# A two-layer attention, conv and pooling step on 8 cores: the units of the static schedule in another order, and the rope tables and norm weights requested later

### Which function is being tuned?

```python
def _layer(x, mod, norm_g, w_in, q_g, k_g, conv_w, conv_b, pool_w, pool_scale, w_out, angs, ctx_k, ctx_v):
    shift, scl, gate = jnp.split(mod, 3, axis=-1)
    xn = _rmsnorm(x, norm_g) * (1 + scl) + shift
    q, k, v, z_a, h_c, b_c, c_c, z_c, u_p, z_p = jnp.split(xn @ w_in, SPLIT_IDX, axis=-1)
    q = _rmsnorm(q.reshape(B, n, 8, 64), q_g); k = _rmsnorm(k.reshape(B, n, 2, 64), k_g)
    ...
    q = _apply_rope(q, angs)
    k_all = concatenate([_apply_rope(k, angs), ctx_k]); v_all = concatenate([v, ctx_v])
    attn = _attend(q, k_all, v_all) * jax.nn.silu(z_a)
    conv = b_c * _short_conv(c_c * h_c, conv_w, conv_b) * jax.nn.silu(z_c)
    pool = _pool_mix(u_p, pool_w, pool_scale) * jax.nn.silu(z_p)
    return x + gate * (concatenate([attn, conv, pool]) @ w_out), k, v

# D_MODEL 1024, DEPTH 2, in_w 2816; mod = silu(c) @ w_ada[l] + b_ada[l], w_ada[l] is 1024 x 3072
# latents: 4 x 2048 rows, with rotary; context: 16 x 256 rows, without; final rmsnorm on both
```

### What was edited?

The load of the norm weights and of the rope tables of K0[0], K0[1], S0[0] and K0[2] is no longer issued before the first list but at WQ, around the load of the query columns. The units of PROGRAM stand in another order, in the first list as well as in the others; the same units are done. In the first list MT 0,0 comes behind MA 0,2, S of both key groups and Y of K0[0] come sooner, RM of K0[1] and K0[0] and the loads at N K0[1],0 come before KV K0[1], and KV K0[0],1 comes behind KV K0[1],1. r1_free names one more event for the same buffer. The hunks of the other lists are left out here; they permute units in the same manner, with small changes of the idle markers.

```diff
@@ -260,79 +260,79 @@
 QE = query_units(S0[3])
 QP = {t: query_units(t, [("KT", t)]) for t in (P0, P1)}
 PROGRAM = [
-    (None, [("WQ", 0), ("MA", 0, 0, 0), ("MA", 0, 0, 1), ("MT", 0, 0), ("MA", 0, 1, 0), ("S", K0[0]), ("MA", 0, 1, 1), ("S", K0[1]), ("MA", 0, 2, 0),
-        ("XE", K0[0]), ("MA", 0, 2, 1), ("MA", 0, 3, 0), ("Y", K0[0]), ("MT", 0, 1), ("MA", 0, 3, 1), ("MT", 0, 2), ("N", K0[0], 0), ("MT", 0, 3),
-        ("N", K0[0], 1), ("Y", K0[1]), ("N", K0[0], 2), ("N", K0[0], 3), ("KV", K0[0], 0), ("KV", K0[0], 1), ("KX", K0[0]), ("RM", K0[0]),
-        ("N", K0[1], 0), ("N", K0[1], 2), ("N", K0[1], 1), ("N", K0[1], 3), ("XE", K0[1]), ("KX", K0[1]), ("KV", K0[1], 0), ("WF", 0),
-        ("KV", K0[1], 1), ("KT", K0[0]), ("RM", K0[1]), ("KC", K0[0]), ("RL", K0[3]), ("KC", K0[1]), ("Q", S0[0], 0), ("KT", K0[1]), ("RM", S0[0]),
-        ("Q", S0[0], 1), ("QC", S0[0], 0), ("Z", S0[0], 0), ("Z", S0[0], 1), ("QC", S0[0], 1), ("Z", S0[0], 2), ("QT", S0[0], 0), ("Q", S0[0], 2),
-        ("QT", S0[0], 1), ("Z", S0[0], 3), ("Q", S0[0], 3), ("QC", S0[0], 2), ("QC", S0[0], 3), ("S", K0[2]), ("QT", S0[0], 2), ("QT", S0[0], 3),
-        ("S", K0[3])]),
-    (S0[0], [("N", K0[2], 0), ("Y", K0[2]), ("RL", S0[1]), ("XE", K0[2]), ("N", K0[2], 1), ("N", K0[2], 2), ("N", K0[2], 3), ("KV", K0[2], 0),
...
+    (None, [("MA", 0, 0, 0), ("WQ", 0), ("S", K0[0]), ("S", K0[1]), ("MA", 0, 0, 1), ("MA", 0, 1, 0), ("MA", 0, 1, 1), ("MA", 0, 2, 0),
+        ("MA", 0, 2, 1), ("MT", 0, 0), ("MT", 0, 1), ("Y", K0[0]), ("MA", 0, 3, 0), ("XE", K0[0]), ("MA", 0, 3, 1), ("N", K0[0], 0), ("MT", 0, 2),
+        ("MT", 0, 3), ("N", K0[0], 2), ("N", K0[0], 1), ("N", K0[0], 3), ("Y", K0[1]), ("KX", K0[0]), ("N", K0[1], 0), ("N", K0[1], 1),
+        ("KV", K0[0], 0), ("N", K0[1], 2), ("N", K0[1], 3), ("RM", K0[1]), ("RM", K0[0]), ("KV", K0[1], 0), ("WF", 0), ("KX", K0[1]), ("XE", K0[1]),
+        ("KV", K0[1], 1), ("KV", K0[0], 1), ("KC", K0[0]), ("KC", K0[1]), ("KT", K0[0]), ("Q", S0[0], 0), ("KT", K0[1]), ("Q", S0[0], 1),
+        ("RM", S0[0]), ("QC", S0[0], 0), ("QC", S0[0], 1), ("Z", S0[0], 0), ("Z", S0[0], 1), ("RL", K0[3]), ("Z", S0[0], 2), ("Q", S0[0], 2),
+        ("QT", S0[0], 0), ("Z", S0[0], 3), ("QT", S0[0], 1), ("Q", S0[0], 3), ("QC", S0[0], 2), ("QC", S0[0], 3), ("S", K0[2]), ("QT", S0[0], 2),
+        ("S", K0[3]), ("QT", S0[0], 3), ("RL", S0[1]), ("Y", K0[2])]),
+    (S0[0], [("N", K0[2], 0), ("N", K0[2], 1), ("N", K0[2], 2), ("N", K0[2], 3), ("KV", K0[2], 0), ("XE", K0[2]), ("Y", K0[3]), ("KV", K0[2], 1),
...
@@ -556,7 +556,7 @@
             k, s = R1_ORDER[i - 1]
             if k == "Z":
                 return [("dve_ga", s, 3)]
-            return [("acc", s, "n", 3)] if k == "Y" else [("dve_mix", s, 6), ("dve_mix", s, 7), ("pool_mix", s, 0), ("pool_mix", s, 1)]
+            return [("acc", s, "n", 2), ("acc", s, "n", 3)] if k == "Y" else [("dve_mix", s, 6), ("dve_mix", s, 7), ("pool_mix", s, 0), ("pool_mix", s, 1)]
 
         R2_ORDER = [u for u in uses(("KC", "QC", "f")) if u[0] in ("KC", "QC") or u[2:] == ("u0",)]
 
@@ -1765,7 +1765,12 @@
                     weights_in(u[1], ("Q", QO, KO), ("Z", ZAO, HCO), ("F", HCO, IN_W))
                 elif kind == "WQ":
                     wait(("pe_ma", 0, 3, 0))
+                    gains_in(0)
+                    rope_load(K0[0])
+                    rope_load(K0[1])
                     weights_in(0, ("Q", QO, KO))
+                    rope_load(S0[0])
+                    rope_load(K0[2])
                 elif kind == "WF":
                     weights_in(0, ("Z", ZAO, HCO), ("F", HCO, IN_W))
                 elif kind == "W2":
@@ -1779,9 +1784,6 @@
             e.wait_ge(*at("pool_half"))
             e.dma_start(out=identb[:], in_=ident_d).then_inc(*up("d_ident"))
             e.dma_start(out=pwb[:], in_=pwm_d).then_inc(*up("d_pwm"))
-            for t in K0[0:3] + [S0[0]]:
-                rope_load(t)
-            gains_in(0)
             weights_in(0, ("K", KO, ZAO))
             for a, plan in PROGRAM:
                 if a:
```

More of the change, by code:

```diff
@@ L271 @@
-    (S0[0], [("N", K0[2], 0), ("Y", K0[2]), ("RL", S0[1]), ("XE", K0[2]), ("N", K0[2], 1), ("N", K0[2], 2), ("N", K0[2], 3), ("KV", K0[2], 0),
[L272 to L287, removed]
-        ("f", P0, "c0"), ("f", P0, "h1"), ("f", P0, "c1"), ("PO", P0, 1), ("f", P0, "zc0"), ("f", P0, "b0"), ("PO", P0, 0), ("f", P0, "zc1"),
[L289 to L313, removed]
-        ("MT", 1, 5), ("Z", S1[0], 2), ("QT", S1[0], 2), ("QT", S1[0], 3)]),
@@ L315 @@
-    (S1[0], [("AT", S0[3], 3), ("Z", S1[0], 3), ("O", S0[3], 0, 0), ("O", S0[3], 0, 1), ("O", S0[3], 1, 0), ("O", S0[3], 1, 1), ("O", S0[3], 2, 0),
-        ("S", K1[3], 0), ("O", S0[3], 2, 1), ("S", K1[3], 1), ("O", S0[3], 3, 0), ("RL", K1[3]), ("S", K1[3], 2), ("O", S0[3], 3, 1), ("idle", 11),
-        ("Y", K1[3]), ("idle", 2), ("S", K1[3], 3), ("XE", K1[3]), ("W2",), ("idle", 9), ("N", K1[3], 0), ("N", K1[3], 1), ("N", K1[3], 2),
-        ("N", K1[3], 3), ("KV", K1[3], 0), ("RM", K1[3]), ("KV", K1[3], 1), ("RL", S1[1]), ("f", S1[0], "zp1"), ("f", S1[0], "zp0"), ("XH", S1[0]),
-        ("KC", K1[3]), ("f", S1[0], "u1"), ("H", S1[0]), ("KT", K1[3]), ("f", S1[0], "u0"), ("idle", 2), ("f", S1[0], "h0"), ("f", S1[0], "c0"),
-        ("f", S1[0], "h1"), ("f", S1[0], "c1"), ("PO", S1[0], 1), ("f", S1[0], "zc0"), ("f", S1[0], "b0"), ("PO", S1[0], 0), ("RM", S1[1]),
-        ("S", P1), ("f", S1[0], "zc1"), ("f", S1[0], "b1"), ("by", 40), ("XH", S1[1]), ("Q", S1[1], 0), ("Z", S1[1], 0), ("H", S1[1]),
-        ("QC", S1[1], 0), ("Q", S1[1], 1), ("QC", S1[1], 1), ("Z", S1[1], 1), ("QT", S1[1], 0), ("Z", S1[1], 2), ("Q", S1[1], 2), ("QT", S1[1], 1),
-        ("Q", S1[1], 3), ("QC", S1[1], 2), ("idle", 8), ("QC", S1[1], 3), ("Z", S1[1], 3), ("QT", S1[1], 2), ("QT", S1[1], 3), ("Y", P1)]),
@@ L324 @@
-    (S1[1], [("N", P1, 0), ("N", P1, 2), ("N", P1, 1), ("N", P1, 3), ("AT", S1[0], 1), ("KV", P1, 0), ("KV", P1, 1), ("KC", P1), ("Q", P1, 0),
-        ("Z", P1, 0), ("O", S1[0], 0, 0), ("O", S1[0], 0, 1), ("O", S1[0], 1, 0), ("KT", P1), ("Z", P1, 1), ("Q", P1, 1), ("O", S1[0], 1, 1),
-        ("QC", P1, 0), ("F", S1[0], 0), ("Z", P1, 2), ("O", S1[0], 2, 0), ("O", S1[0], 2, 1), ("QT", P1, 0), ("QC", P1, 1), ("F", S1[0], 1),
-        ("O", S1[0], 3, 0), ("Q", P1, 2), ("O", S1[0], 3, 1), ("F", S1[0], 2), ("Z", P1, 3), ("QT", P1, 1), ("F", S1[0], 3), ("Q", P1, 3),
-        ("QC", P1, 2), ("f", P1, "zp1"), ("f", P1, "zp0"), ("f", P1, "u1"), ("QC", P1, 3), ("QT", P1, 2), ("f", P1, "u0"), ("QT", P1, 3),
-        ("f", P1, "h0"), ("f", P1, "c0"), ("idle", 4), ("f", P1, "h1"), ("f", P1, "c1"), ("PO", P1, 1), ("f", P1, "zc0"), ("f", P1, "b0"),
-        ("PO", P1, 0), ("f", P1, "zc1"), ("f", P1, "b1"), ("by", 40), ("f", S1[1], "zp1"), ("f", S1[1], "zp0"), ("f", S1[1], "u1"), ("by", 51),
-        ("f", S1[1], "u0"), ("O", P1, 0, 0), ("O", P1, 0, 1), ("O", P1, 1, 0), ("O", P1, 1, 1), ("O", P1, 2, 0), ("F", P1, 0), ("O", P1, 2, 1),
-        ("O", P1, 3, 0), ("O", P1, 3, 1), ("f", S1[1], "h0"), ("f", S1[1], "c0"), ("f", S1[1], "h1"), ("f", S1[1], "c1"), ("F", P1, 2),
-        ("PO", S1[1], 1), ("F", P1, 3), ("f", S1[1], "zc0"), ("F", P1, 1), ("f", S1[1], "b0"), ("PO", S1[1], 0), ("f", S1[1], "zc1"),
-        ("f", S1[1], "b1"), ("OA", S1[1], 0, 0), ("OA", S1[1], 0, 1), ("OA", S1[1], 1, 0), ("OA", S1[1], 1, 1)]),
@@ L335 @@
-    (None, [("OA", S1[1], 2, 0), ("OA", S1[1], 2, 1), ("OA", S1[1], 3, 0), ("AT", S1[1], 3), ("O", S1[1], 0, 0), ("O", S1[1], 0, 1),
+    (None, [("MA", 0, 0, 0), ("WQ", 0), ("S", K0[0]), ("S", K0[1]), ("MA", 0, 0, 1), ("MA", 0, 1, 0), ("MA", 0, 1, 1), ("MA", 0, 2, 0),
[6 more added lines that the diff above has]
+        ("S", K0[3]), ("QT", S0[0], 3), ("RL", S0[1]), ("Y", K0[2])]),
@@ new lines @@
+    (S0[0], [("N", K0[2], 0), ("N", K0[2], 1), ("N", K0[2], 2), ("N", K0[2], 3), ("KV", K0[2], 0), ("XE", K0[2]), ("Y", K0[3]), ("KV", K0[2], 1),
+        ("N", K0[3], 0), ("idle", 4), ("N", K0[3], 1), ("N", K0[3], 2), ("N", K0[3], 3), ("XE", K0[3]), ("RM", K0[2]), ("KV", K0[3], 0),
+        ("RM", K0[3]), ("XH", S0[0]), ("KC", K0[2]), ("CK", 0), ("RM", S0[1]), ("H", S0[0]), ("KT", K0[2]), ("KV", K0[3], 1), ("f", S0[0], "zp1"),
+        ("KC", K0[3]), ("f", S0[0], "zp0"), ("f", S0[0], "u1"), ("KT", K0[3]), ("by", 26), ("f", S0[0], "u0"), ("f", S0[0], "h0"),
+        ("f", S0[0], "c0"), ("XH", S0[1]), ("f", S0[0], "h1"), ("f", S0[0], "c1"), ("PO", S0[0], 1), ("f", S0[0], "zc0"), ("f", S0[0], "b0"),
+        ("PO", S0[0], 0), ("f", S0[0], "zc1"), ("idle", 4), ("f", S0[0], "b1"), ("Y", S0[1]), ("MA", 0, 4, 0), ("H", S0[1]), ("idle", 8),
+        ("N", S0[1], 0), ("N", S0[1], 1), ("MA", 0, 4, 1), ("N", S0[1], 2), ("N", S0[1], 3), ("Q", S0[1], 0), ("Q", S0[1], 1), ("Z", S0[1], 0),
+        ("QC", S0[1], 0), ("Z", S0[1], 1), ("Z", S0[1], 2), ("MT", 0, 4), ("QC", S0[1], 1), ("idle", 8), ("QT", S0[1], 0), ("idle", 2),
```

(36 more changed lines are left out.)

21 lines of the change are left out of this document (added).

### What does the profiler show before the change?

The page is one execution under the profiler, slowest core; times in us unless marked ns, Lnnn a source line. Parts: engine busy times, 40 slices in busy tenths (PEclk is TensorE's granted clock), DMA queues, the critical chain, the costliest instruction groups (busy, mean ns, idle before and its releaser), DMA issues.

```text
span 1086.4 us, 20840 instructions; the slowest of 8 cores (1076.4 to 1086.4 us)
## 1 busy us (share of the span) xinstructions
PE 877.5 (81%) x7932; PEld 426.9 (39%) x7932; DVE 545.0 (50%) x964; ACT 630.8 (58%) x792; POOL 351.7 (32%) x407
## 2 busy tenths in 40 slices
PE   2375589898799899979888686868978869998983
...
POOL 2026423143043325323320253331343322532424
PEclk9997799989899999999999598896999989999997
DMA  8899700209000001500224189022041001120111
GB/s 202 244 279 143 198 2 1 79 15 65 20 21 21 10 2 40 152 34 2 78 78 117 20 165 174 22 79 40 2 90 29 1 1 40 40 59 2 40 59 78
DMA packets 41298, 74.53 MB, mean 69 GB/s; under 512 B 8880, under 2 KB 17328, under 8 KB 41200
## 3 DMA queue, kind: packets, MB, share of 16 engines
...
## 4 chain that ended last, share of the span: by engine, by line
PE 59%; ACT 12%; DVE 10%; issue 7%; DMA 6%; POOL 4%; SPq 1%; DVEq 0%; POOLq 0%; ACTq 0%
PE pp L794 11%; PE pp L946 10%; PE pp L982 10%; PE pp L860 8%; ACT pt L1173 7%; PE pp L744 5%; PE pp L765 4%; DMA wo<-w_ada 3%; PE pp L703 2%; PE pp L660 2%; DMA qg<-w_ada 2%; PE pp L680 2%; ACT junk L1043 2%; DMA xb<-xs 1%; SPq L1842 1%
## 5 line engine op out<-in xcount | busy, mean ns | idle before, releaser
L1173 ACT ACTIVATE pt<-pp 128x1024 bf16<-128x1024 f32 x448 | 454.5, 1023 | 268.6 <-PE pp L946 251.5
L794 PE MATMUL pp<-xn,wi 128*128 128x512 bf16 x672 | 169.5, 387 | 3.1 <-DVE mixf L1353 1.1
L946 PE MATMUL pp<-qg,kv 64*128 64x512 bf16 x576 | 119.1, 410 | 43.1 <-ACT pt L1173 41.0
L982 PE MATMUL pp<-kv,pt 128*128 128x65 bf16 x2304 | 126.3, 200 | 10.8 <-ACT pt L1173 7.0
L982 PEld LDWEIGHTS pp<-kv,pt 128*128 128x128 bf16 x2304 | 90.7, 100 | 82.1 <-issue 74.6
L1707 POOL TENSOR_TENSOR xb<-R,xb 128x512 f32<-128x512 f32 x60 | 78.2, 1308 | 119.4 <-DVE R L1443 102.7
L946 PEld LDWEIGHTS pp<-qg,kv 64*128 64x128 bf16 x576 | 28.0, 94 | 151.0 <-ACT pt L1173 88.1
L1627 POOL TENSOR_SCALAR ss<-ss 128x8 f32<-128x8 f32 x42 | 9.8, 234 | 226.5 <-DVE ss L1269 226.2
L794 PEld LDWEIGHTS pp<-xn,wi 128*128 128x128 bf16 x672 | 59.2, 99 | 59.4 <-issue 3.7
L1443 DVE TENSOR_TENSOR R<-pp,gbc 128x512 f32<-128x512 f32 x64 | 43.6, 688 | 60.9 <-PE pp L860 55.7
L1634 POOL TENSOR_TENSOR rs<-ss,half 128x8 f32<-128x8 f32 x42 | 70.2, 1672 | 9.3 <-POOL ss L1627 9.1
...
## 6 DMA issues: line engine op xcount, KB each, us to landing
wo<-w_ada SPq DMA_DIRECT2D x48, 256.0 KB, 6.0
qg<-w_ada SPq DMA_DIRECT2D x48, 256.0 KB, 4.3
...
mixf<-rows POOLq DMA_DIRECT2D x14, 256.0 KB, 6.5
...
```

Source lines behind the costliest of these rows:

```text
L794: mm = first(e.matmul(banks[b], lhsT=wi[:, k, FEATS[name]:FEATS[name] + 128], rhs=xn_of(t)[:, k, :], start=(k == 0), stop=(k == 7)))
L946: mm = e.matmul(banks[st + ab], lhsT=KT[64 * ab:64 * ab + 64, kt * 128:(kt + 1) * 128], rhs=q[64 * ab:64 * ab + 64, j, :], start=True, sto ...
L982: mm = e.matmul(banks[4 + ab][:, 66 * i:66 * i + 65], lhsT=pt[:, idx % NPT, ab * 512 + i * 128:ab * 512 + (i + 1) * 128], rhs=V[:, vt, ab, ...
L1173: e.activation(out=pt[:, idx % NPT, :], in_=pp[:, st * 512:(st + 2) * 512], func=AF.Exp, scale=0.125)._wait_ge(*at("st", a, idx)).then_inc ...
```

### What were the times without the change?

| | before |
|---|---|
| time, median of 3 runs (lowest to highest) | 1089.29 us (1086.15 to 1090.98) |
| time of the profiled execution | 1089.01 us |
| its span, slowest core (core 1) | 1086.4 us |
| spans of all cores | 1076.4 to 1086.4 us |
| busy: PE / ACT / DVE / POOL | 877.5 / 630.8 / 545.0 / 351.7 us |

### What happened to the run time?

New time over old: 0.9942, so faster.

| | before | after |
|---|---|---|
| time, median of all runs | 1090.98 us (23 runs) | 1084.93 us (23 runs) |
| ratio after / before, 95% interval | | 0.9942 [0.9926, 0.9959] |
| time of the profiled execution | 1089.01 us | 1079.03 us |
| its span, slowest core | 1086.4 us (core 1) | 1077.3 us (core 2) |
| busy: PE / ACT / DVE / POOL | 877.5 / 630.8 / 545.0 / 351.7 us | 875.5 / 631.5 / 539.9 / 352.0 us |

The kernel is faster by 0.58%, 6.3 us of 1091; the ratio leaves out executions in which one die ran at a lower clock, and the two medians do not. The busy times are nearly the same, so the gain is idle time. This is part 2 of the page after, by slices of 26.9 us.

A forecast was written before the change was run, and what follows sets the result against it. Loading was taken to bound the kernel's start. From 1089.3 us, 5 us for moved bytes and 1 us for rope products were subtracted, other lists counting 0: about 1083.5 us, range 1073 to 1093 us.

The forecast's parts named there:

- the 6 us forecast for the start of the kernel: Start, up to the key matmuls: 5 us from sooner landing rows plus 1 us from GpSimd's rope products.
- The loads in front of the key rows shrink by 1.18 MB, so the path shifts by 5 us.: First 60 us: tables and norm weights leave the loading, so K0[1]'s rows and the path behind come 5.1 us sooner.
- GpSimd issues five more loads ahead of the statistics, some 3.7 us, at little cost.: At WQ: issues take some 3.7 us, K0[0]'s statistics come 1.4 us sooner instead of 5 us, level with ScalarE's branch.
- The rope products ahead of the keys give 1 us.: First list: GpSimd's rope products stand before the key matmuls instead of between them, 1 us gained.
- The other lists hold the same work, so I count 0, with 6 us either way.: Lists after the first: permuted with the same work, counted as 0 with a spread of some 6 us either way.
- The other side, "the moved bytes come back and the later lists wait longer": 60 to 95 us and later lists: the 5 us handed back, PE and ScalarE wait longer, about 1095 us; slower by over 0.5%: 0.17.

### Why was the prediction right in the time and wrong in the cause?

The measured outcome is 0.9942 of the time before, 6.3 us less, against a forecast of 1083.5 us from 1089.3 us, 5.8 us less. That the two are so close is luck: of the 6 us forecast for the start of the kernel 1.1 us were measured, and most of the gain came from lists whose change was counted as 0. The main cause is one wait of TensorE late in the kernel, in the list beside the attention of the query group S0[3]: there the first half of a modulation group of the second layer was due 2.4 us after its buffers had been freed, while its load took 7.3 us. TensorE waited 4.94 us (3.4 to 4.9 us over the cores), and ScalarE's exponentials with it. The new order puts two more attention items in between, and the wait shrinks to 0.76 us. With this unit alone moved in the kernel before, the time was 0.9957 [0.9938, 0.9976] of before, 4.7 us less; with it moved back in the kernel after, and one transpose of queries with it, 0.9999 [0.9974, 1.0024].

**"The loads in front of the key rows shrink by 1.18 MB, so the path shifts by 5 us."** The first half came true, the second failed, and this is the term of the sum that was mis-sized. The key rows of the second row group, K0[1], are asked for 5.8 us sooner (44.0 us against 49.9 us), but they land only 2.2 us sooner (62.5 us against 64.7 us; 1.7 us in the median of the cores), because the tables are now asked for while these rows are under way and share the DMA engines with them. From the request to the landing the engines are busy 0.97 of the time in both kernels (at 280 GB/s, and 266 GB/s before), and the part of GpSimd's queue in it grows from 0.26 MB in 14.8 us to 0.84 MB in 18.5 us. With the loads moved and nothing else the rows came 1.8 us sooner on core 1, the first exponential of the attention 0.6 us sooner in the median of the cores, and the time was 0.998 [0.995, 1.001] of before. I had let the bytes vanish at the point where I moved them to; they went into the very load that the path waits for. The Trainium skill (DMA: Bandwidth & Descriptors, Queues, rings and completion order) says that a DMA engine takes turns between the queues that have work for it. The 18.3 us for rows that took 14.7 us before agree with that, though no run here looks into one engine's turns.

**"GpSimd issues five more loads ahead of the statistics, some 3.7 us, at little cost."** The issues took 3.6 us (0.56, 1.53 and 1.54 us), and the statistics of K0[0] came 2.3 us sooner instead of 1.4 us. They did not end last, and this step held. What it left out came later: behind these loads GpSimd was held up for 4.8 to 7.6 us at another load issue, and the squared sums of the keys waited for it for 0.1 to 3.7 us.

**"The rope products ahead of the keys give 1 us."** Wrong in sign. The same list puts the second half of the keys of K0[0] behind those of K0[1], so that K0[0] gets its norm second while VectorE wants it first: its first rotation step starts at 87.8 us instead of 84.2 us. With the new order and the old loads the first query matmul was 1.8 us later than before. Together with the loads the start ends level at the queries, and 1.1 us ahead at the first exponential; executions with the same start differ by as much there (124.1 to 125.7 us).

**"The other lists hold the same work, so I count 0, with 6 us either way."** This term failed; most of the gain was here. The work is the same (877.5 and 875.5 us busy on TensorE), but a list sets when a load is wanted, and a wait in it stops both TensorE and ScalarE. With the start of before and only the later lists of after the time was 0.9951 [0.9932, 0.997]. The wait of 4.94 us stood in the waits of TensorE of the kernel before, and the diff there moves the unit from two attention items behind the freeing unit to four; I had followed neither. The spread of 6 us took in what came of it, but no reason stood behind the 0.

**The other side, "the moved bytes come back and the later lists wait longer".** Half of it took place: the bytes came back, and the new lists lose 5.4 us between the first and the 152nd of the 448 exponentials of the attention. The largest piece of that can be read in the timeline of the kernel after, where (core 2) TensorE now comes to the transpose of the keys of K0[2] (L733) before VectorE has rotated them (L1301):

```profile
156.41 0.42 DVE L1301 TENSOR_TENSOR R<-R 128x512 bf16<-128x512 bf16 x1
...
156.98 0.59 PE L733 MATMUL pp<-identb,R 128*128 128x128 bf16 x4 [2.87 <-DVE R L1301]
...
157.50 0.61 PE L946 MATMUL pp<-qg,kv 64*128 64x512 bf16 x2
...
158.47 1.90 PE L703 MATMUL pp<-wi,qg 128*128 128x256 bf16 x8
```

The four exponentials around it take 11.1 us and not 6.4 us, with the same 80 matmuls in both kernels. TensorE waits 2.87 us, and the eight matmuls of L703 behind it take 1.90 us, which took 1.04 us in the kernel before. That this wait costs 4.7 us and not 2.87 us goes with the clock: it is granted 0.98 from 150 to 156 us and 0.50 from 156 to 159.7 us, where the kernel before has 1.00, and two matmuls of L946 take 0.39 us just before the wait and 0.61 us just behind it. The Trainium skill (TensorE: Matmul & The Clock Gate, The HAM clock gate) says that the throttled clock is the default and activity releases it; the traces agree: TensorE goes on at 0.50, its lower level of 1.2 GHz, behind this wait and behind the one of 4.94 us, and is back at full clock later. At the place of the 4.94 us the low clock is not the wait's alone, as the kernel after falls to 0.50 there too (729.9 to 738.0 us) with no wait over 0.8 us just before it.

What stays open: from the exponential 368 to the end the new lists win another 3.7 us (188.6 us against 192.3 us), 2.6 us of it in the last 40 exponentials, where TensorE waits 1.0 us for ScalarE and not 2.6 us. It is open too which units give the gains of 3.9 us at exponential 220 and 3.4 us at 332 or the loss of 3.8 us at 328. No run isolated these, nor how much of the 5.4 us lost comes from the one wait shown.
